# An eight-stage transformer kernel: a new order at the opening of its three attentions, and two heads' logits issued as a pair in every second step

## The chip, the cores and the metric

The kernel runs on one core of a Trainium2 chip. A core has a matrix engine (PE, or TensorE), three engines for elementwise work (DVE or VectorE, ACT or ScalarE, POOL or GpSimd), and queues that start transfers (SP's queue carries the weights here, POOL's the weights of the modulation). Each engine takes its own instructions in order; engines wait for each other on semaphores. The metric is the device time of one execution in microseconds (us).

## The reference

One block and then two layers of another, on x of 256 tokens by 1024 columns. Cut to what matters here:

```python
# first block: a gated attention (8 heads) with a pooling branch, then a convolutional feed-forward
q, k, v, p, g_attn, g_pool = split((rms_norm(x, g) * (1 + scale1) + shift1) @ w_in)
q, k = rms_norm(heads(q)), rms_norm(heads(k))
attn = softmax(q @ k.T * scale + bias, causal) @ v          # per head, 256 x 256
merged = sigmoid(g_attn) * (attn @ w_a) + sigmoid(g_pool) * (pool(p) @ w_p)
x = x + gate1 * (merged @ w_out)
x = x + gate2 * (silu(u_g) * u_v) @ w_down
# second block, two layers: ffn, mixer, ffn; the mixer is swa (window 128, 16 query heads on
# 4 key heads, a sink) in the first layer and fox in the second (16 heads)
F = cumsum(log_sigmoid(h @ w_f + b_f))                      # fox only, per head
s = q @ k.T + F[q] - F[k]                                   # fox only
y = softmax(s, causal) @ v ; x = x + mod * (y @ w_out)
```

`c @ ada_w + ada_b` gives shifts, scales and gates. All of it is in float32.

## The kernel before

There are eight stages in this order: moba, conv, ffn, swa, ffn, ffn, fox, ffn. The three attention stages are moba (8 heads), swa and fox (16 heads each). x stays in the core's memory, 256 tokens as two tiles of 128. The weights stream in over SP's queue as units of 128 x 2048 into a ring of five. A float32 product is made of three passes on PE: a unit arrives raw, ACT copies it to a rounded `hi` (line 535), DVE subtracts to get `lo` (line 968, `split_through` and `split_to` in the code), and PE adds hi with hi, lo with hi and hi with lo. On the side DVE folds the modulation's weights, in pieces that POOL's queue brings in ("pieces", line 926); the tables `PIECES_AT`, `SUMS_AT`, `COLS_AT` and `GATES_AT` say at which unit of weights a piece is loaded and where PE sums it, turns it to a column and turns a gate.

An attention stage has three parts.

- The opening. PE makes q, k, v as blocks of 128 tokens x 512 columns (`block_rows`, lines 1601 to 1603). ACT squares a block, DVE sums it (`block_sums`, 1077), ACT takes the root, DVE scales the block (`block_norm`, 1092, into `std`), PE turns it (`turn_block`, 1615), ACT copies it to QT or KT (`block_evict`, 682). In fox there is a forget chain as well: PE makes the product f, DVE and ACT make a log-sigmoid and its running sum, and a transfer brings the result in as `f_rows`.
- The steps. Step t of `attention_step` has PE issue the logits of head t+1, turn the probabilities of head t-2 (1656) and multiply those of head t-3 by v (1674, 1676). DVE masks the logits and takes their maximum (`max_of`, 1110 and 1111, one `am_done` per head), ACT takes the exponents, DVE divides, PE turns, ACT copies the turned tile (`work`, 716), PE multiplies. After each second head ACT copies the result to `o_hi` (722), DVE subtracts `o_lo` (1129). Between these, PE has rows of blocks that the opening left (`step_rows`), a few products that only keep it busy (`busy`), and from step 10 on units of the output product (`step_out`, 1436 to 1438).
- The rest of the output product.

The order is written out by hand for every engine. So the time at which PE goes on in the steps is set by the semaphore at the head of its queue: what stands behind a waiting instruction waits too. There are two logits banks, used by even and odd heads in turn, which is why the logits of head t+1 wait for the maximum of head t-1.

Of the kernel before, what the change touches and what calls it, by code (L numbers as in the profile page):

```python
# [12 lines left out]
P = 128  # L13
D = 1024
T = 256
# [36 lines left out]
ROWS_FROM = {"swa": 12, "fox": 16}  # L52
ROWS_STEP = {"swa": 2, "fox": 7}
# [21 lines left out]
for s0, kind0 in enumerate(KINDS):  # L75
    w0, n0 = W0[s0], CHUNKS_IN[s0]
    if kind0 in ("conv", "ffn"):

        from0, over = (2, 26) if n0 > 10 else (3, 27)
        turns, at_sums = [], []
        for c0 in range(n0):
            for p0 in range(4 * c0, 4 * c0 + 4):
                u0 = from0 + (p0 * over // (4 * n0) if n0 > 4 else p0)
                if c0 > 2:
                    u0 = max(u0, at_sums[c0 - 3])
                PIECES_AT[w0 + u0] = PIECES_AT.get(w0 + u0, 0) + 1
            u1 = u0 + 2
            if len(at_sums) > 1 and len(turns) < 2 and u1 >= at_sums[-1] + 2:  # L90
                turns.append(u1)
                u1 += 2
            if at_sums:
                u1 = max(u1, at_sums[-1] + 2)
            at_sums.append(u1)
            SUMS_AT[w0 + u1] = 1
            COLS_AT[w0 + min(u1 + 1, 32)] = 1
        turns += [at_sums[-1] + 3 + 3 * i0 for i0 in range(2)][len(turns):]
        GATES_AT[w0 + turns[0]], GATES_AT[w0 + turns[1]] = (s0, 0), (s0, 1)
    elif kind0 == "moba":  # L100
        for u0 in (2, 3, 4, 4, 5, 5, 6, 7, 8, 9, 10, 11, 12, 12, 13, 14, 14, 15, 16, 16, 17, 17, 18, 18):
            PIECES_AT[w0 + u0] = PIECES_AT.get(w0 + u0, 0) + 1
        SUMS_AT.update({w0 + u: 1 for u in (7, 9, 13, 17, 19, 22)})
        COLS_AT.update({w0 + u: 1 for u in (8, 10, 14, 18, 20, 23)})
        GATES_AT[w0 + 15], GATES_AT[w0 + 21] = (s0, 0), (s0, 1)
# [22 lines left out]
def build(nc, a, consts, buckets, out):  # L128
    ctx = ExitStack()
    with ctx:  # L130
# [395 lines left out]
        def _(act):  # L526
# [149 lines left out]

            def block_evict(s, e):
# [87 lines left out]
            modulated(0, 0)  # L765
            modulated(0, 1)
            split_to(1)
# [3 lines left out]
            for s, kind in enumerate(KINDS):  # L771
# [54 lines left out]
                elif kind == "swa":  # L826
# [7 lines left out]
                    gate_copy(s, 1)  # L834
                    block_square(s, 2)
                    block_root(s, 2)
                    block_values(s, 1)
                    block_evict(s, 0)
                    split_through(s, 5)
                    block_evict(s, 1)  # L840
                    block_square(s, 3)
                    block_root(s, 3)
                    block_evict(s, 2)
                    block_evict(s, 3)
                    block_square(s, 4)
                    split_through(s, 6)
                    for t in range(HEADS[kind] + 3):
                        attention_step(s, t)
                        if t == 0:
                            block_root(s, 4)  # L850
                        elif t == 2:
                            block_evict(s, 4)
                            block_square(s, 5)
                        elif t == 3:
                            block_root(s, 5)
                        elif t == 5:
                            block_evict(s, 5)
                        if t in (1, 3, 5, 7):
                            split_through(s, 7 + (t - 1) // 2)
                        elif t == 17:  # L860
                            split_through(s, 11)
                    split_through(s, NUNITS[kind] + 1)
                else:
# [7 lines left out]
                    block_square(s, 2)  # L871
                    block_root(s, 2)
                    block_evict(s, 0)
                    split_through(s, 5)
# [3 lines left out]
                    nc.scalar.activation(fz[:, 3, :], fz[:, 2, :], ACT.Ln, bias=ones[0:16, 0:1]).then_inc(f_ln, 1)  # L878
                    block_evict(s, 1)
                    block_square(s, 3)  # L880
                    block_root(s, 3)
                    split_through(s, 6)
                    block_evict(s, 2)
                    block_values(s, 0)
                    split_through(s, 7)
                    block_evict(s, 3)
# [22 lines left out]
        def _(dve):  # L909
# [331 lines left out]
            split_h(0, 0)  # L1241
            split_h(0, 1)
            split_to(1)
            for s, kind in enumerate(KINDS):
# [9 lines left out]
                elif kind == "moba":  # L1254
# [4 lines left out]
                    block_norm(s, 0)  # L1259
                    split_through(s, 4)  # L1260
                    block_sums(s, 1)
                    block_norm(s, 1)
                    split_through(s, 5)
# [4 lines left out]
                    split_through(s, 6)  # L1268
                    dve.wait_ge(bias_in, 16)
                    for t in range(HEADS[kind] + 3):  # L1270
                        attention_step(s, t)
                        if t in (0, 2, 4, 6, 8):
                            split_through(s, 7 + t // 2)
# [19 lines left out]
                elif kind == "swa":  # L1293
# [3 lines left out]
                    block_sums(s, 1)  # L1297
                    split_through(s, 4)
                    block_norm(s, 1)
# [6 lines left out]
                    for t in range(HEADS[kind] + 3):  # L1306
                        attention_step(s, t)
                        if t in (0, 3):
                            block_sums(s, 4 + t // 3)
                            block_norm(s, 4 + t // 3)  # L1310
# [3 lines left out]
                else:  # L1314
# [3 lines left out]
                    split_through(s, 4)  # L1318
                    block_norm(s, 1)
                    block_sums(s, 2)  # L1320
                    split_through(s, 5)
                    block_norm(s, 2)
# [4 lines left out]
                                                   op0=ALU.mult, op1=ALU.min).then_inc(fz_ready, 1)  # L1327
                    dve.wait_ge(f_ln, 1)
# [6 lines left out]
                    block_sums(s, 3)  # L1335
                    block_norm(s, 3)
# [9 lines left out]
                                            ALU.mult).then_inc(nft_ready, 1)  # L1346
                    split_through(s, 7)
# [13 lines left out]
        def _(pe):  # L1361
# [256 lines left out]
            def step_rows(s, t):  # L1618

                kind = KINDS[s]  # L1620
                first = ROWS_FROM[kind] + ROWS_STEP[kind] * t
                for r in range(first, min(first + ROWS_STEP[kind], 2 * KD * (len(BLOCKS[kind]) - 2))):
                    n = r // KD
                    block_rows(s, 2 + n // 2, n % 2, r % KD, r % KD + 1)

            def logits(s, h):
                n = HEAD0[s] + h
                if n >= 2:
                    pe.wait_ge(am_done, n - 1)
# [4 lines left out]
                if h in (SWITCH, SWITCH + 1) and KINDS[s] == "fox":  # L1634
                    pe.wait_ge(v_ready, V0[s] + 3 + h - SWITCH)
                L, row = logit_bank(h), HD * (h % 2)
                q = QT[row:row + HD, h // 2, :]
                k = (KT[row:row + HD, 4 + h // 4, :] if KINDS[s] == "swa" else KT[row:row + HD, h // 2, :])
                if KINDS[s] != "fox":
                    mm(L[:, 0:P], q[:, 0:P], k[:, 0:P], start=True, stop=True)  # L1640
                    mm(L[:, P:384], q[:, P:T], k, start=True, stop=True).then_inc(qk_done, 1)
                    return

                f_q, f_k = f_rows[row:row + 4, 8 + h // 2, :], f_rows[row:row + 4, h // 2, :]
                mm(L[:, 0:P], q[:, 0:P], k[:, 0:P], start=True, stop=False, skip_group_check=True)
                mm(L[:, 0:P], f_q[:, 0:P], f_k[:, 0:P], start=False, stop=True, skip_group_check=True)
                mm(L[:, P:384], q[:, P:T], k, start=False, stop=False, skip_group_check=True)
                mm(L[:, P:384], f_q[:, P:T], f_k, start=False, stop=True, skip_group_check=True).then_inc(qk_done, 1)
# [30 lines left out]
            def attention_step(s, t):  # L1679
# [4 lines left out]
                if t + 1 < nh:  # L1684
# [112 lines left out]
            for s, kind in enumerate(KINDS):  # L1797
# [43 lines left out]
                else:  # L1841
# [6 lines left out]
                    block_rows(s, 0, 1, 0, KD)  # L1848
                    if kind == "swa":
                        block_rows(s, 1, 1, 0, 4)  # L1850
                        turn_block(s, 0)
                        block_rows(s, 1, 1, 4, KD)
                        turn_block(s, 1)
                        block_rows(s, 2, 0, 0, 6)
                        turn_block(s, 2)
                        block_rows(s, 2, 0, 6, KD)
                        block_rows(s, 2, 1, 0, 4)
                        turn_block(s, 3)
                        steps(s, (2, 5))
# [8 lines left out]
                    ins.then_inc(fl_done, 1)  # L1868
                    block_rows(s, 1, 1, 0, 4)
                    turn_block(s, 0)  # L1870
                    block_rows(s, 1, 1, 4, KD)
                    turn_block(s, 1)
                    block_rows(s, 2, 0, 0, KD)
                    turn_block(s, 2)
                    block_rows(s, 2, 1, 0, 4)
                    turn_block(s, 3)
                    block_rows(s, 2, 1, 4, KD)
# [47 lines left out]
```

## Time and profile before

| | before |
|---|---|
| median of 3 runs | 1499.24 us (1498.57 to 1499.58) |
| the profiled execution | 1496.46 us, its span 1494.7 us |
| PE busy | 1408.8 us, 94% of the span |
| DVE, ACT busy | 1085.8 us and 732.8 us |
| mean granted clock of PE | 0.982 |

The profiled execution is 2.78 us below the median. The clock column of a view is a share of PE's full rate: 1.00 is 2.4 GHz and 0.50 is 1.2 GHz. A wait in square brackets behind an instruction is the idle time of its engine just before it, with the instruction or transfer that ended it.

### The profile page before, as it was taken

The page shows a single profiled execution, that of the slowest core. Times are in us where ns is not written, and L with a number is a line of the kernel's source. Part 1 is how long each engine was busy: PE and PEld are TensorE (multiplying, and loading weights), DVE is VectorE, ACT ScalarE, POOL GpSimd, SP SyncE. Part 2 cuts the span into 40 slices and gives each one's busy share as a digit, 9 for nine tenths or more (in the row PEclk, how much of TensorE's full clock was granted, in tenths as well). Part 3 has the DMA queues.
Part 4 walks back from the last instruction along what each step waited for, and adds up shares of the span by engine and source line. Part 5 has one row for each costly group of instructions (what it writes and reads, how often), then busy time and mean ns, then how long its engine had stood idle before and what let it go on. Part 6 is the DMA issues. An engine that isn't in the chain of part 4 may idle for free.

```text
span 1494.7 us, 18521 instructions
## 1 busy us (share of the span) xinstructions
PE 1408.8 (94%) x7262; PEld 1165.3 (78%) x7262; DVE 1085.8 (73%) x1523; ACT 732.8 (49%) x1036; POOL 140.3 (9%) x199
## 2 busy tenths in 40 slices
PE   2799898999989999988999999999999899999998
PEld 1578888999968888765678887788887676788886
DVE  5857887998988998747478778788877446466444
ACT  3454446444564334667553445643337557554332
POOL 1100100111001221000011110011110100000000
PEclk9899999999999999998999999999999989999999
DMA  9775756877959998440378886688963631475552
GB/s 351 252 221 178 259 180 208 277 266 241 314 161 347 343 355 303 161 167 4 102 242 309 302 294 242 219 302 294 304 235 113 199 113 57 141 253 176 184 183 76
DMA packets 189289, 333.63 MB, mean 223 GB/s; under 512 B 8850, under 2 KB 132478, under 8 KB 188180
## 3 DMA queue, kind: packets, MB, share of 16 engines
q1 hardware_dynamic: 161392, 236.02, 46.9%
q0 software_dynamic: 27232, 96.21, 18.9%
q8 instruction: 58, 0.95, 0.3%
q10 hardware_dynamic: 580, 0.23, 0.1%
q14 instruction: 27, 0.22, 0.0%
HBM read 331.27 MB, written 1.15 MB: 222 GB/s over the span
## 4 chain that ended last, share of the span: by engine, by line
PE 77%; DVE 10%; ACT 5%; DMA 4%; issue 3%; SPq 0%; ACTq 0%; POOL 0%; DVEq 0%; POOLq 0%
PE bank L1473 10%; PE bank L1475 10%; PE bank L1474 10%; PE bank L1436 8%; PE bank L1438 7%; PE bank L1437 7%; DVE lo L968 4%; PE bank L1368 3%; PE bank L1369 3%; PE bank L1370 3%; DMA ada<-in_ada_w 2%; DVE ada_sum L926 2%; PE bank L1601 2%; PE bank L1603 2%; PE bank L1602 2%
## 5 line engine op out<-in xcount | busy, mean ns | idle before, releaser
L968 DVE TENSOR_TENSOR lo<-raw,hi 128x2048 fp32r<-128x2048 f32 x215 | 490.9, 2286 | 83.5 <-ACT hi L535 82.7
L535 ACT ACTIVATE hi<-raw 128x2048 fp32r<-128x2048 f32 x215 | 405.8, 1910 | 31.4 <-DMA raw<-in_w_out 21.1
L1473 PE MATMUL bank<-hi,h_hi 128*128 128x512 f32 x704 | 278.1, 395 | 3.6 <-DVE lo L968 1.9
L1475 PE MATMUL bank<-hi,h_lo 128*128 128x512 f32 x704 | 274.6, 390 | 0.0
L1474 PE MATMUL bank<-lo,h_hi 128*128 128x512 f32 x704 | 274.1, 389 | 0.0
L1436 PE MATMUL bank<-hi,o_hi 128*128 128x512 f32 x504 | 203.7, 404 | 11.6 <-DVE lo L968 9.5
L1438 PE MATMUL bank<-hi,o_lo 128*128 128x512 f32 x504 | 197.3, 391 | 0.0
L1437 PE MATMUL bank<-lo,o_hi 128*128 128x512 f32 x504 | 196.5, 390 | 0.0
L647 ACT ACTIVATE KT<-bank 128x256 f32<-128x256 f32 x88 | 33.8, 384 | 311.9 <-PE bank L1475 311.9
L1473 PEld LDWEIGHTS bank<-hi,h_hi 128*128 128x128 f32 x704 | 132.2, 188 | 33.3 <-DVE lo L968 3.8
L1475 PEld LDWEIGHTS bank<-hi,h_lo 128*128 128x128 f32 x704 | 132.1, 188 | 28.1
L1474 PEld LDWEIGHTS bank<-lo,h_hi 128*128 128x128 f32 x704 | 132.3, 188 | 26.3
L1368 PE MATMUL bank<-h_hi,hi 128*128 128x256 f32 x480 | 138.0, 287 | 2.0 <-DVE lo L968 2.0
L1369 PE MATMUL bank<-h_lo,hi 128*128 128x256 f32 x480 | 135.7, 283 | 0.0
L1370 PE MATMUL bank<-h_hi,lo 128*128 128x256 f32 x480 | 135.7, 283 | 0.0
L926 DVE SCALAR_TENSOR_TENSOR ada_sum<-ada,c_act,ada_sum 128x512 f32<-128x512 f32 x156 | 117.1, 751 | 13.4 <-DMA ada<-in_ada_w 6.8
L1436 PEld LDWEIGHTS bank<-hi,o_hi 128*128 128x128 f32 x504 | 94.7, 188 | 33.7 <-DVE lo L968 12.9
L926 DVE SCALAR_TENSOR_TENSOR ada_sum<-V,c_act,ada_sum 128x512 f32<-128x512 f32 x152 | 113.9, 750 | 4.3 <-DVE ada_sum L926 0.5
L491 POOL DMA_DIRECT2D ada<-in_ada_w x100 | 71.2, 712 | 458.5 <-DVE ada_sum L926 423.5
L491 POOL DMA_DIRECT2D V<-in_ada_w x76 | 54.0, 711 | 618.8 <-DVE ada_sum L926 369.6
L1438 PEld LDWEIGHTS bank<-hi,o_lo 128*128 128x128 f32 x504 | 94.6, 188 | 20.8
L1437 PEld LDWEIGHTS bank<-lo,o_hi 128*128 128x128 f32 x504 | 94.9, 188 | 17.5
(213 smaller groups left out, 2012.6 us busy)
## 6 DMA issues: line engine op xcount, KB each, us to landing
raw<-in_ffn_w SPq DMA_DIRECT2D x176, 512.0 KB, 5.3
ada<-in_ada_w POOLq DMA_DIRECT2D x100, 512.0 KB, 5.7
raw<-in_ffn_w SPq DMA_DIRECT2D x44, 1024.0 KB, 6.5
V<-in_ada_w POOLq DMA_DIRECT2D x76, 512.0 KB, 5.6
raw<-in_w_up SPq DMA_DIRECT2D x22, 1024.0 KB, 5.8
raw<-in_w_in SPq DMA_DIRECT2D x16, 1024.0 KB, 6.9
raw<-in_fox_w_in SPq DMA_DIRECT2D x12, 1024.0 KB, 5.3
raw<-in_w_down SPq DMA_DIRECT2D x11, 1024.0 KB, 6.2
```

The costliest lines, as they stand in the source:

```text
L535: nc.scalar.activation(hi[:, n % NS, :], raw[:, n % NS, :], ACT.Copy).then_inc(hi_ready, 1)
L926: nc.vector.scalar_tensor_tensor(acc, in0=src, scalar=c_act[:, col:col + 1], in1=acc, op0=ALU.mult, op1=ALU.add).then_inc(ada_step, 1)
L968: nc.vector.tensor_tensor(lo[:, n % NS, :], raw[:, n % NS, :], hi[:, n % NS, :].bitcast(F32), ALU.subtract).then_inc(lo_ready, 1)
L1368: mm(outp, wh, xh, start=start, stop=False, skip_group_check=True)
L1369: mm(outp, wh, xl, start=False, stop=False, skip_group_check=True)
L1370: return mm(outp, wl, xh, start=False, stop=stop, skip_group_check=True)
L1436: mm(outp, xk_hi, wh[:, k, cut], start=start, stop=False, skip_group_check=True)
L1437: mm(outp, xk_hi, wl[:, k, cut], start=False, stop=False, skip_group_check=True)
L1438: ins = mm(outp, xk_lo, wh[:, k, cut], start=False, stop=stop, skip_group_check=True)
L1473: mm(bank[:, :], xk_hi, wh[:, i, :], start=k == 0, stop=False, skip_group_check=True)
L1474: mm(bank[:, :], xk_hi, wl[:, i, :], start=False, stop=False, skip_group_check=True)
L1475: ins = mm(bank[:, :], xk_lo, wh[:, i, :], start=False, stop=k == KD - 1, skip_group_check=True)
```

## The change

There are four edits.

1. In the steps, logits are issued only in odd steps (and at t=0), for two heads: head h's and head h+1's products stand in turn. They wait for the maximum of head t, where head t+1's wait was for the maximum of head t-1.
2. Moba's opening: the second unit of weights is split between the two halves of h instead of behind both. Fewer pieces are reduced ahead of the attention: one after each of the first two `block_norm`, one after the split of unit 6, and one in each odd step up to 9. The tables follow.
3. Swa's opening: blocks are turned and copied one block earlier, PE has 18 products fewer before the first logits; the rows left over are 3, 3 and 2 in the first steps, behind the step's turn and values. Blocks 4 and 5 share one ACT root (`block_roots`, step 3), are scaled together in step 4, and are turned in steps 5 and 6. `busy` begins at step 3 instead of 2.
4. Fox's opening: the product f comes right behind the gates' rows and the forget chain comes ahead of the third block's sums and scaling on DVE and ACT. The steps carry 8 rows each in steps 0 to 5, where they carried 7 and the first seven stood ahead of the logits.

```diff
-ROWS_FROM = {"swa": 12, "fox": 16}
-ROWS_STEP = {"swa": 2, "fox": 7}
+ROWS_FROM = {"swa": 8, "fox": 16}
+ROWS_STEP = {"swa": (3, 3, 2), "fox": (8,) * 6}
...
             def logits(s, h):
...
-                    pe.wait_ge(am_done, n - 1)
+                    pe.wait_ge(am_done, n)
...
+                heads = [(logit_bank(i), slice(HD * (i % 2), HD * (i % 2 + 1)), i) for i in (h, h + 1)]
...
+                    for L, rows, i in heads:
+                        mm(L[:, 0:P], q(rows, i, 0), k(rows, i)[:, 0:P], start=True, stop=True)
+                    for L, rows, i in heads:
+                        mm(L[:, P:384], q(rows, i, 1), k(rows, i), start=True, stop=True).then_inc(qk_done, 1)
...
-                if t + 1 < nh:
+                if t % 2 and t + 1 < nh:
                     logits(s, t + 1)
...
                     if t == 0:
-                        step_rows(s, 0)
                         pe.wait_ge(bk_ready, N0[s] + 4)
                     attention_step(s, t)
                     if t in turns:
                         turn_block(s, 4 + turns.index(t))
-                    if t:
-                        step_rows(s, t)
-                    if kind == "swa" and 2 <= t < 9:
+                    step_rows(s, t)
+                    if kind == "swa" and 3 <= t < 9:
                         busy(3)
...
             split_to(0)
             split_h(0, 0)
+            split_to(1)
             split_h(0, 1)
-            split_to(1)
```

On PE, the logits of fox's heads 0 and 1 (banks 0 and 1; `f_rows` products add the forget term to a bank). Before:

```order
L1645 MATMUL bank0<-KT,QT 128x128
L1646 MATMUL bank0<-f_rows_51 128x128
L1647 MATMUL bank0<-KT,QT 128x256
L1648 MATMUL bank0<-f_rows_51 128x256
L1645 MATMUL bank1<-KT,QT 128x128
L1646 MATMUL bank1<-f_rows_51 128x128
L1647 MATMUL bank1<-KT,QT 128x256
L1648 MATMUL bank1<-f_rows_51 128x256
```

After:

```order
L1659 MATMUL bank0<-KT,QT 128x128
L1659 MATMUL bank1<-KT,QT 128x128
L1661 MATMUL bank0<-f_rows_51 128x128
L1661 MATMUL bank1<-f_rows_51 128x128
L1664 MATMUL bank0<-KT,QT 128x256
L1664 MATMUL bank1<-KT,QT 128x256
L1666 MATMUL bank0<-f_rows_51 128x256
L1666 MATMUL bank1<-f_rows_51 128x256
```

The eight products are the same; those of head 1 now stand between those of head 0.

On DVE, moba's opening, from the split of unit 2 on (`ada_sum` rows are pieces; `hstd` and `std` rows are a block's sums, reciprocal and scaling). Before:

```order
L968 TENSOR_TENSOR lo<-raw,hi 128x2048
L926 SCALAR_TENSOR_TENSOR ada_sum<-ada,c_act,ada_sum 128x512 x2
L1077 TENSOR_REDUCE hstd<-sq 128x8
L1085 RECIPROCAL hstd<-hstd 128x8
L1092 TENSOR_TENSOR std<-bank,hstd 128x512
L968 TENSOR_TENSOR lo<-raw,hi 128x2048
L926 SCALAR_TENSOR_TENSOR ada_sum<-ada,c_act,ada_sum 128x512 x4
L1077 TENSOR_REDUCE hstd<-sq 128x8
L1085 RECIPROCAL hstd<-hstd 128x8
L1092 TENSOR_TENSOR std<-bank,hstd 128x512
```

After:

```order
L972 TENSOR_TENSOR lo<-raw,hi 128x2048
L1081 TENSOR_REDUCE hstd<-sq 128x8
L1089 RECIPROCAL hstd<-hstd 128x8
L1096 TENSOR_TENSOR std<-bank,hstd 128x512
L930 SCALAR_TENSOR_TENSOR ada_sum<-ada,c_act,ada_sum 128x512 x2
L972 TENSOR_TENSOR lo<-raw,hi 128x2048
L1081 TENSOR_REDUCE hstd<-sq 128x8
L1089 RECIPROCAL hstd<-hstd 128x8
L1096 TENSOR_TENSOR std<-bank,hstd 128x512
L930 SCALAR_TENSOR_TENSOR ada_sum<-ada,c_act,ada_sum 128x512 x2
```

Six rows of pieces stood ahead of the second block's scaling; two do now, and none ahead of the first block's.

On DVE, fox's opening, from behind the second block's sums (before) or scaling (after) on; the rows on `ada` and `f_parts` of 16x256 are the forget chain. Before:

```order
L968 TENSOR_TENSOR lo<-raw,hi 128x2048
L1085 RECIPROCAL hstd<-hstd 128x8
L1092 TENSOR_TENSOR std<-bank,hstd 128x512
L1077 TENSOR_REDUCE hstd<-sq 128x8
L968 TENSOR_TENSOR lo<-raw,hi 128x2048
L1085 RECIPROCAL hstd<-hstd 128x8
L1092 TENSOR_TENSOR std<-bank,hstd 128x512
L1324 TENSOR_SCALAR ada<-bank,fb 16x256
L1326 SCALAR_TENSOR_TENSOR ada<-ada 16x256
L1329 SCALAR_TENSOR_TENSOR ada<-ada 16x256
L1333 SCALAR_TENSOR_TENSOR ada<-ones,ada 16x256
```

After:

```order
L1330 TENSOR_SCALAR ada<-bank,fb 16x256
L1332 SCALAR_TENSOR_TENSOR ada<-ada 16x256
L972 TENSOR_TENSOR lo<-raw,hi 128x2048
L1336 SCALAR_TENSOR_TENSOR ada<-ada 16x256
L1340 SCALAR_TENSOR_TENSOR ada<-ones,ada 16x256
L1343 CAST f_parts<-ada 16x256
L1345 TENSOR_TENSOR f_parts<-ada,f_parts 16x256
L1347 TENSOR_SCALAR f_parts<-f_parts 16x256
L1350 TENSOR_SCALAR f_parts<-f_parts 16x256
L1081 TENSOR_REDUCE hstd<-sq 128x8
L1089 RECIPROCAL hstd<-hstd 128x8
L1096 TENSOR_TENSOR std<-bank,hstd 128x512
```

The forget chain has moved from behind the third block's scaling to ahead of its sums; one split and a block's sums and scaling no longer stand ahead of it.

## Rows read from the trace of the kernel before

**Rows 1.** The page: busy us, share of the span and instructions per engine.
```profile
PE 1408.8 (94%) x7262; PEld 1165.3 (78%) x7262; DVE 1085.8 (73%) x1523; ACT 732.8 (49%) x1036; POOL 140.3 (9%) x199
```

**Rows 2.** Windows: moba's opening, swa's and fox's steps; length, busy per engine, clock, transfers.
```profile
42.68:90.01 47.33, 40.20 (x160) 31.75 (x160) 32.50 (x39) 21.95 (x29) 5.31 (x8) 0.89 0.69 227
663.84:735.05 71.21, 59.76 (x261) 37.79 (x260) 41.18 (x147) 47.17 (x121) 0.45 (x1) 0.90 0.13 43
```

**Rows 3.** Waits of PE in moba's opening: total us, times, longest.
```profile
PE bank L1615 <- DVE std L1092: 4.7, 2, 2.4
PE bank L1601 <- DVE lo L968: 2.5, 1, 2.5
```

**Rows 4.** Waits of PE in moba's pooling, 137 to 179 us.
```profile
PE bank L1368 <- DVE o_lo L1286: 3.3, 1, 3.3
```

**Rows 5.** Waits of PE in swa's opening and steps, 641 to 736 us.
```profile
PE bank L1656 <- ACT work L716: 5.8, 7, 1.9
PE bank L1640 <- DVE stat L1111: 4.6, 3, 3.2
```

**Rows 6.** Waits of PE in fox's opening and steps, 1153 to 1290 us.
```profile
PE bank L1645 <- DMA f_rows<-forget_rows: 2.1, 1, 2.1
PE bank L1656 <- ACT work L716: 1.4, 3, 0.9
PE bank L1615 <- ACT KT L682: 1.1, 1, 1.1
...
PE bank L1615 <- ACT QT L682: 0.9, 1, 0.9
```

**Rows 7.** Timeline of PE in moba's first steps: start, duration, instruction, count, idle before.
```profile
90.02 0.50 PE L1640 MATMUL bank<-KT,QT 64*128 64x128 f32 x4
...
93.94 0.48 PE L1640 MATMUL bank<-KT,QT 64*128 64x128 f32 x2
...
94.79 0.38 PE L1368 MATMUL bank<-h_hi,hi 128*128 128x256 f32 x1
```

**Rows 8.** Timeline of DVE in moba's first steps.
```profile
93.86 1.53 DVE L926 SCALAR_TENSOR_TENSOR ada_sum<-ada,c_act,ada_sum 128x512 f32<-128x512 f32 x2
...
95.52 0.42 DVE L1111 CUSTOM_DVE_ANT_0 work<-bank,TB 128x256 f32<-128x256 f32 x1
```

**Rows 9.** Timeline of PE at fox's logits: heads 0 and 1, and one head later.
```profile
1189.49 0.63 PE L1645 MATMUL bank<-KT,QT 64*128 64x128 f32 x2 [2.08 <-DMA f_rows<-forget_rows]
...
1192.11 0.79 PE L1645 MATMUL bank<-KT,QT 64*128 64x128 f32 x2
```

**Rows 10.** The same at a single head of fox, and the turn behind it.
```profile
1205.27 0.48 PE L1645 MATMUL bank<-KT,QT 64*128 64x128 f32 x2
...
1206.87 0.33 PE L1656 MATMUL bank<-ident,work 128*128 128x128 f32 x1
```

**Rows 11.** Timeline of PE in a late step of fox.
```profile
1249.97 0.38 PE L1676 MATMUL bank<-work,V 128*64 128x128 f32 x2
1250.28 0.49 PE L1645 MATMUL bank<-KT,QT 64*128 64x128 f32 x2
...
1254.04 0.49 PE L1645 MATMUL bank<-KT,QT 64*128 64x128 f32 x2 [0.56 <-DVE stat L1111]
```

**Rows 12.** Timeline of DVE in fox's step 4.
```profile
1228.68 0.20 DVE L1085 RECIPROCAL hstd<-hstd 128x8 f32<-128x8 f32 x1 [3.85 <-ACT hstd L674]
...
1229.60 2.28 DVE L968 TENSOR_TENSOR lo<-raw,hi 128x2048 fp32r<-128x2048 f32 x1
```

**Rows 13.** Windows: stretches of PE's clock; length, busy per engine, clock, transfers.
```profile
49.59:53.00 3.41, 3.26 (x8) 2.58 (x9) 3.38 (x5) 1.56 (x1) 0.00 (x0) 0.50 0.04 17
...
670.81:681.05 10.24, 9.67 (x28) 6.15 (x28) 9.22 (x27) 7.89 (x22) 0.00 (x0) 0.50 0.21 69
...
1189.64:1203.29 13.65, 13.65 (x31) 8.82 (x32) 8.11 (x21) 7.03 (x15) 0.00 (x0) 0.50 0.11 44
1244.50:1257.00 12.50, 11.73 (x54) 6.99 (x53) 7.43 (x20) 10.17 (x20) 0.00 (x0) 1.00 0.39 138
```

More of the change, by code:

```diff
@@ L100 @@
     elif kind0 == "moba":
-        for u0 in (2, 3, 4, 4, 5, 5, 6, 7, 8, 9, 10, 11, 12, 12, 13, 14, 14, 15, 16, 16, 17, 17, 18, 18):
+        for u0 in (2, 7, 8, 9, 10, 11, 12, 12, 13, 14, 15, 16, 16, 17, 18, 18):
             PIECES_AT[w0 + u0] = PIECES_AT.get(w0 + u0, 0) + 1
-        SUMS_AT.update({w0 + u: 1 for u in (7, 9, 13, 17, 19, 22)})
-        COLS_AT.update({w0 + u: 1 for u in (8, 10, 14, 18, 20, 23)})
-        GATES_AT[w0 + 15], GATES_AT[w0 + 21] = (s0, 0), (s0, 1)
+        SUMS_AT.update({w0 + u: 1 for u in (7, 9, 11, 14, 18, 20)})
+        COLS_AT.update({w0 + u: 1 for u in (8, 10, 12, 15, 19, 21)})
+        GATES_AT[w0 + 16], GATES_AT[w0 + 22] = (s0, 0), (s0, 1)
 C_ADAB, C_N1, C_N2, C_NG2 = 0, 64, 72, 80
@@ L675, in block_root, with block_roots @@
                                      scale=1.0 / HD).then_inc(bstd_ready, 1)
+            def block_roots(s, e):
+                act.wait_ge(bsum_done, N0[s] + e + 2)
+                nc.scalar.activation(hstd[:, :, :], hstd[:, :, :], ACT.Sqrt, bias=eps[:, 0:1],
+                                     scale=1.0 / HD).then_inc(bstd_ready, 2)
             def block_evict(s, e):
@@ L870, in _ @@
                     gate_copy(s, 1)
[L871 to L874, printed above, removed]
                     act.wait_ge(fz_ready, 2)
@@ L878, in _ @@
                     nc.scalar.activation(fz[:, 3, :], fz[:, 2, :], ACT.Ln, bias=ones[0:16, 0:1]).then_inc(f_ln, 1)
+                    block_evict(s, 0)
+                    block_square(s, 2)
+                    split_through(s, 5)
+                    block_root(s, 2)
                     block_evict(s, 1)
@@ L1259, in _ @@
                     block_norm(s, 0)
+                    pieces(1)
                     split_through(s, 4)
@@ L1262, in _ @@
                     block_norm(s, 1)
+                    pieces(1)
                     split_through(s, 5)
@@ L1268, in _ @@
                     split_through(s, 6)
+                    pieces(1)
                     dve.wait_ge(bias_in, 16)
@@ L1271, in _ @@
                         attention_step(s, t)
+                        pieces(int(t in (1, 3, 5, 7, 9)))
                         if t in (0, 2, 4, 6, 8):
@@ L1309, in _ @@
                             block_sums(s, 4 + t // 3)
-                            block_norm(s, 4 + t // 3)
+                        elif t == 4:
+                            block_norm(s, 4)
+                            block_norm(s, 5)
                         if t in (1, 2, 4, 6, 8):
@@ L1346, in _ @@
                                             ALU.mult).then_inc(nft_ready, 1)
+                    block_sums(s, 2)
+                    block_norm(s, 2)
+                    split_through(s, 5)
+                    block_sums(s, 3)
+                    block_norm(s, 3)
                     split_through(s, 7)
@@ L1620, in step_rows @@
                 kind = KINDS[s]
-                first = ROWS_FROM[kind] + ROWS_STEP[kind] * t
-                for r in range(first, min(first + ROWS_STEP[kind], 2 * KD * (len(BLOCKS[kind]) - 2))):
+                first = ROWS_FROM[kind] + sum(ROWS_STEP[kind][:t])
+                for r in range(first, first + sum(ROWS_STEP[kind][t:t + 1])):
                     n = r // KD
@@ L1633, in logits @@
                     pe.wait_ge(bk_ready, N0[s] + len(NORMED[KINDS[s]]))
[L1634 to L1638, printed above, removed]
+                    if KINDS[s] == "fox":
+                        pe.wait_ge(v_ready, V0[s] + 4)
@@ L1639, in logits @@
+                heads = [(logit_bank(i), slice(HD * (i % 2), HD * (i % 2 + 1)), i) for i in (h, h + 1)]
+                q = lambda rows, i, t: QT[rows, i // 2, P * t:P * (t + 1)]
+                k = lambda rows, i: KT[rows, 4 + i // 4, :] if KINDS[s] == "swa" else KT[rows, i // 2, :]
                 if KINDS[s] != "fox":
-                    mm(L[:, 0:P], q[:, 0:P], k[:, 0:P], start=True, stop=True)
-                    mm(L[:, P:384], q[:, P:T], k, start=True, stop=True).then_inc(qk_done, 1)
+                    for L, rows, i in heads:
+                        mm(L[:, 0:P], q(rows, i, 0), k(rows, i)[:, 0:P], start=True, stop=True)
+                    for L, rows, i in heads:
+                        mm(L[:, P:384], q(rows, i, 1), k(rows, i), start=True, stop=True).then_inc(qk_done, 1)
@@ L1642, in logits @@
                     return
[L1644 to L1648, printed above, removed]
+                four = lambda rows: slice(rows.start, rows.start + 4)
@@ new lines, in logits @@
+                for L, rows, i in heads:
+                    mm(L[:, 0:P], q(rows, i, 0), k(rows, i)[:, 0:P], start=True, stop=False, skip_group_check=True)
+                for L, rows, i in heads:
+                    mm(L[:, 0:P], f_rows[four(rows), 8 + i // 2, 0:P], f_rows[four(rows), i // 2, 0:P], start=False,
+                       stop=True, skip_group_check=True)
+                for L, rows, i in heads:
+                    mm(L[:, P:384], q(rows, i, 1), k(rows, i), start=False, stop=False, skip_group_check=True)
@@ L1650, in turn @@
+                for L, rows, i in heads:
+                    mm(L[:, P:384], f_rows[four(rows), 8 + i // 2, P:T], f_rows[four(rows), i // 2, :], start=False,
+                       stop=True, skip_group_check=True).then_inc(qk_done, 1)
             def turn(s, h):
@@ L1847, in _ @@
                     gate_rows(s, 1)
-                    block_rows(s, 0, 1, 0, KD)
                     if kind == "swa":
-                        block_rows(s, 1, 1, 0, 4)
+                        block_rows(s, 0, 1, 0, 4)
                         turn_block(s, 0)
-                        block_rows(s, 1, 1, 4, KD)
+                        block_rows(s, 0, 1, 4, KD)
                         turn_block(s, 1)
-                        block_rows(s, 2, 0, 0, 6)
+                        block_rows(s, 1, 1, 0, 6)
                         turn_block(s, 2)
-                        block_rows(s, 2, 0, 6, KD)
-                        block_rows(s, 2, 1, 0, 4)
+                        block_rows(s, 1, 1, 6, KD)
+                        block_rows(s, 2, 0, 0, 5)
                         turn_block(s, 3)
-                        steps(s, (2, 5))
+                        block_rows(s, 2, 0, 5, KD)
+                        steps(s, (5, 6))
                         continue
@@ L1868, in _ @@
                     ins.then_inc(fl_done, 1)
+                    block_rows(s, 0, 1, 0, 4)
+                    turn_block(s, 0)
+                    block_rows(s, 0, 1, 4, KD)
                     block_rows(s, 1, 1, 0, 4)
-                    turn_block(s, 0)
+                    turn_block(s, 1)
                     block_rows(s, 1, 1, 4, KD)
-                    turn_block(s, 1)
-                    block_rows(s, 2, 0, 0, KD)
                     turn_block(s, 2)
-                    block_rows(s, 2, 1, 0, 4)
+                    block_rows(s, 2, 0, 0, 6)
                     turn_block(s, 3)
-                    block_rows(s, 2, 1, 4, KD)
+                    block_rows(s, 2, 0, 6, KD)
+                    block_rows(s, 2, 1, 0, KD)
                     steps(s, (3, 4, 5, 6))
```

34 lines of the change are left out of this document (13 added, 21 removed).

## The prediction

> **What bounds the kernel now.** I read the page first: PE is busy for 1408.8 of 1494.7 us [rows 1], so only some 80 us of the span can be won back by better order, and anything else must shorten PE's own work. The page's chain that ended last runs mostly over PE too. Next I read the windows of the stretches that the change touches. In moba's opening PE is busy for 40.20 of 47.33 us at a mean clock of 0.89, in swa's steps for 59.76 of 71.21 at 0.90 [rows 2]. So each of these stretches holds two kinds of loss, idle time and time at half clock. Then PE's waits by what ended them [rows 3 to 6], the timelines of PE and DVE around them [rows 7 to 12], and the windows of the clock [rows 13]. In swa and fox neither DVE nor ACT is full; what PE waits for there is a chain of short steps through both, and PE takes its queue in order, so a wait in the logits holds back the turn, the values and the rows behind it.
>
> **Edit 1, the pairs: what they save.** In moba's step 0 two heads' logits are issued one behind the other, and their four first products together last 0.50; those of a single head later last 0.48 and the whole head 0.85 (93.94 to 94.79) [rows 7]. So two heads of 64 rows run beside each other, and a pair saves a head: 0.85. Moba has three such pairs (heads 0 and 1 had it already), -2.55; swa has seven, for which I take the same price, -5.95.
>
> Fox has no such row. Its heads have four products each, two of which take the 4-row `f_rows`; issued head by head they do not overlap (1189.49 to 1192.11 is 2.62 for a head at half clock [rows 9]), and a single head takes 1.60 at full clock (1205.27 to 1206.87 [rows 10]). Product by product in turn, two products of one shape stand beside each other as in moba. I take a head per pair, 8 x 1.60 = -12.8; the bounds are 0 (by rows 9) and -12.8. I choose the upper one because the new order brings the products of 64 rows together in the way that overlaps in rows 7.
>
> The Trainium skill, "TensorEngine Tiling (Array Packing)", Key Properties, says that a change of tiling mode drains TensorE while different tiles can run in parallel. By it a head-by-head order drains between its products, which fits rows 9, and an order in turn would save the 12.8; by rows 9 alone the sum below would be 12.8 higher.
>
> **Edit 1: the wait that it adds.** In an odd step PE now waits for the maximum of head t, where it waited for that of head t-1. Queued behind that wait on PE are the turn, the values and the rows; ACT's copies and DVE's `o_lo` wait for these. The maximum of head t stands on DVE behind the `o_lo` and the split that belong to the step before. How long this takes from the end of the values is seen in a late step of fox: values end at 1250.28, and the next logits that wait for such a maximum start at 1254.04, 3.76 later [rows 11]. Before, PE filled nearly all of this with a head's logits, a turn and values, and waited 0.56 [rows 11]. After, the pair itself stands first, and nothing fills it but what PE has left of the step before. So by hand, step by step, at full clock:
>
> - Moba. At step 1 DVE has a piece (1.53) ahead of the maximum, which ends at 95.94 (95.52 + 0.42) [rows 8], while PE stands at these logits from 93.94 [rows 7]: 2.0. The same at step 5, 2.0, and 0.6 at step 3.
> - Swa. Step 1: 0.6. Step 3: two splits (2 x 2.28, price from [rows 12]) stand ahead of the maximum, and two rows of a block on PE (some 1.4) cover a part: 3.2. Step 5: the chain of 3.76 and the scaling of blocks 4 and 5 ahead of it, twice 0.9 (0.20 and 0.69 of which [rows 12] shows the first): 5.6. Steps 7 and 9: 3.76 less `busy`'s three products of about 0.33 (by the row of one turn [rows 10]): 2.8 each. Step 11: none, the output unit of step 10 covers it. Step 13: 3.76 less the split, 1.5.
> - Fox. Step 4: with eight rows a step, unit 11 is wanted a step earlier. DVE waits 3.85 there for ACT's root, then scales (0.9), then splits unit 11 to 1231.88 (2.28) [rows 12]; that is 7.0 from when DVE is free, of which PE covers about 1.4 by the turn and a pair's remainder: 5.6. This is the one stall that edit 4 makes; the bounds are 3.9 and 7.0. Steps 7, 9 and 13: 4.1 (ACT has a block to copy in between), 3.8, 3.8. Step 11: 0.8.
>
> The bounds of these waits are 0.56 [rows 11], if ACT and DVE come that much sooner, and the values here plus one split each.
>
> **Edits 2 to 4: the waits that go.** Moba's opening loses 4.7 (two waits for `std`: the pieces in front of it have moved) and 2.5 (unit 1's split) [rows 3]; I leave 1.0 of new wait in their place. The pieces move to odd steps, which is the price of 2.0 twice above. In the pooling one piece less stands ahead of the pooled `o_lo`: 1.5 of the 3.3 [rows 4] goes (bounds 0 and 3.3). Moba together: -7.2 + 1.0 + 2.0 + 0.6 + 2.0 - 1.5 = -3.1.
>
> Swa's 5.8 and 4.6 [rows 5] are replaced by 0.6 + 3.2 + 5.6 + 2.8 + 2.8 + 1.5, and 0.9 late in the stage stays: 17.4 against 10.4, +7.0. One set of `busy` less is -1.0 (three products at 0.33).
>
> Fox's opening loses the wait for `f_rows` (2.1) and one of about 1 for QT or KT [rows 6]. The forget chain starts earlier by two blocks of PE's work, so the four transfers land before the logits; the 21 products fewer ahead of the logits come back as rows in the steps. Fox's waits were 6.1 (2.1 + 1.4 + 1.1 + 0.9 [rows 6] + 0.6); they become 5.6 + 4.1 + 3.8 + 3.8 + 0.8, with 0.9 in the opening and 0.9 at the end: 19.9, +13.8. The moved roots, copies and splits cost nothing by themselves: their engines have idle time in these stretches (DVE 41.18 and ACT 47.17 busy of 71.21 [rows 2]). Transfers on SP's and POOL's queues are the same in number; SP's units are wanted up to 10 us earlier in moba, where the transfers' share is 0.69 [rows 2] (32.7 us of work in what becomes some 37 us). That still fits; if it didn't, moba's gain would be halved.
>
> **The clock.** Behind waits PE falls to half clock. There are six such stretches, the first behind the wait of 2.5 in moba, with 3.26 of busy time, the last behind the 2.08 in fox, with 13.65 [rows 9, 13]; their busy time is 38.9, half of which, 19.5, is lost, 3.25 per stretch. All six waits in front of them are changed by the edits, so 19.5 goes. The new waits of 2.8 or more are eight: four in swa, four in fox. At 3.25 each they cost 26.0; moba's two of 2.0 I count at nothing, since of the two waits for `std` [rows 3] only one had a stretch behind it. Net +6.5. The bounds are -19.5 (no new stretch: from 1244.50 to 1257.00, with waits of up to 0.56, the clock stayed at 1.00 [rows 13]) and about +20 (swa's and fox's steps at 0.50 from their first long wait to their last).
>
> The Trainium skill, "TensorE: Matmul & The Clock Gate", Why this matters for your kernels, warns that idle gaps between bursts of matmuls bring the half clock back, which speaks against this change. The rows agree in part: behind a wait in swa it stayed for 10.24 us [rows 13], behind one of the two in moba it did not come.
>
> **The sum.** Waits -3.1 + 7.0 + 13.8 = +17.7; pairs -21.3; `busy` -1.0; clock +6.5. That is +1.9 on the profiled execution: 1496.46 + 1.9 = 1498.4. The median of the runs lies 2.78 above that execution, so 1501.1. Moba should win some 9 us (with two stretches of half clock), fox should lose some 6.
>
> **Rivals.**
>
> - *The clock holds.* The place is PE behind the eight new waits, the price 3.25 each. For it: the last stretch of [rows 13], and one wait of moba without a drop. Against it: the new waits are longer than any that the clock got through there but one. With none followed by half clock the time is 1501.1 - 26.0 = 1475; with half of them 1488. From two of the eight on it comes out faster than before (1.9 + 3 us make 4.9; 4.9 / 3.25 = 1.5). Chance 0.25.
> - *Fox's products in turn do not run beside each other.* For it: rows 9. The pairs then save 8.5 instead of 21.3: 1514. Chance 0.11.
> - *Half clock through the steps.* The waits come every second step, so PE may stay at 0.50 from one to the next. For it: 13.65 us at a stretch in fox [rows 13]. It adds up to 13: 1514. Chance 0.13.
> - *Moba's weights come too late* for the shorter opening: 5 lost, 1506. Chance 0.05. Little speaks for it by the share of 0.69.
>
> **How the numbers follow.** The forecast has 0.46; its own range, by the bounds of the waits and by one or two stretches more or fewer, is 1494 to 1509. A difference under 0.2%, 3.0 us, can't be told from none for this kernel. The forecast's range reaches below 1496.2 with 0.09, lies within 3.0 of 1499.24 with 0.22 and above with 0.15. Faster: 0.25 + 0.09 = 0.34. Same: 0.22. Slower: 0.15 + 0.11 + 0.13 + 0.05 = 0.44. The range for 8 in 10 leaves out the end of the first rival and the upper parts of the second and third: 1485 to 1514.
>
> **What would show it.** In the profile after: moba's first logits some 10 us earlier than 90.02, with no wait for `std`; the fox pair's eight products in about 1.6 us; the wait for `f_rows` gone; in swa and fox a wait of 3 to 6 us for `stat` in odd steps, and in fox one for unit 11's `lo` in step 4; half clock behind most of them. I am wrong if these waits are under 2 us (DVE reaches the maximum sooner than my hand schedule has it), if they leave the clock alone, or if the pair takes two heads' time.

## The result, and the profile after

The changed kernel takes 1493.52 us (median of 6 runs, 1489.49 to 1494.43) against 1499.41 before (6 runs, 1498.11 to 1500.88). The ratio is 0.9955, with a 95% interval from 0.9941 to 0.9969: 0.45% faster. The forecast was 1501.1, a change too small to tell. The range (1485 to 1514) holds the time; the forecast of a change too small to tell does not hold, as the whole interval lies on the faster side. The profiled execution after took 1494.22 us, 2.2 less than the one before; its span is 1492.4.

First the stretches, as in [rows 2]: moba's opening up to its first logits, and the steps of swa and of fox, each to the end of its stage (length, busy time of each engine, clock, transfers).

```profile
43.20:80.34 37.14, 37.14 (x161) 30.22 (x161) 27.97 (x33) 20.33 (x28) 2.85 (x4) 0.93 0.73 235
648.81:734.03 85.22, 67.88 (x311) 45.15 (x311) 46.57 (x153) 48.53 (x128) 1.42 (x2) 0.88 0.17 54
1171.77:1292.73 120.96, 102.16 (x453) 71.80 (x453) 53.86 (x147) 66.72 (x132) 1.45 (x2) 0.84 0.26 87
```

Moba's opening is 10.2 shorter, and PE has no idle time left in it; the waits of [rows 3] are gone. Up to the end of the stage, swa's steps took 79.5 before and fox's 105.8; in both the idle time has grown.

The waits of PE answer to [rows 3 to 6]: in moba from its first logits to the end of the pooling, in swa from its opening on, in fox from its opening on (total, times, longest).

```profile
PE bank L1652 <- DVE stat L1115: 4.3, 3, 1.8
PE bank L1378 <- DVE lo L972: 2.3, 1, 2.3
```

```profile
PE bank L1652 <- DVE stat L1115: 15.4, 5, 4.7
...
PE bank L1675 <- ACT work L723: 0.9, 1, 0.9
```

```profile
PE bank L1659 <- DVE stat L1115: 7.9, 3, 3.8
PE bank L1611 <- DVE lo L972: 5.2, 1, 5.2
PE bank L1659 <- ACT V L701: 3.7, 1, 3.7
...
PE bank L1675 <- ACT work L723: 0.9, 1, 0.9
PE bank L1625 <- DVE std L1096: 0.6, 1, 0.6
```

What was many short waits for turned tiles (`work`) is now a few long ones in front of the pairs (`stat`, the maximum). The wait for `f_rows` is gone, the one for unit 11's `lo` has come.

The first pair of fox, product by product in turn, answers to [rows 9, 10]:

```profile
1171.77 0.49 PE L1659 MATMUL bank<-KT,QT 64*128 64x128 f32 x4
1172.20 0.33 PE L1661 MATMUL bank<-f_rows 4*128 4x128 f32 x2
1172.45 0.70 PE L1664 MATMUL bank<-KT,QT 64*128 64x256 f32 x4
1173.09 0.38 PE L1666 MATMUL bank<-f_rows 4*128 4x256 f32 x2
1173.40 0.50 PE L1611 MATMUL bank<-hi,h_hi 128*128 128x512 f32 x1
```

Two heads take 1.63 (1171.77 to 1173.40), what one head took before.

And the clock, as in [rows 13]: the first and last stretch at half clock between swa's first wait and its last, and the three of fox.

```profile
659.22:666.05 6.83, 6.12 (x22) 3.69 (x22) 3.58 (x17) 4.75 (x9) 0.00 (x0) 0.50 0.36 115
...
707.01:710.42 3.41, 3.41 (x9) 2.30 (x9) 1.55 (x8) 0.43 (x1) 0.00 (x0) 0.50 0.00 0
1208.77:1215.59 6.82, 4.70 (x11) 3.77 (x12) 3.84 (x9) 1.61 (x5) 0.00 (x0) 0.50 0.00 0
1229.25:1249.73 20.48, 15.58 (x54) 8.80 (x55) 9.88 (x32) 11.51 (x25) 0.00 (x0) 0.50 0.03 11
1259.97:1270.21 10.24, 9.37 (x29) 6.27 (x30) 2.71 (x15) 1.48 (x5) 0.00 (x0) 0.50 0.00 0
```

Swa has five such stretches where it had two; fox spends 37.5 us at half clock where it spent 13.65. Behind each of the eight waits of 2.9 us or more in swa and fox, PE was at half clock, and so it was behind swa's last, of 1.6.

Where the time went in the two profiled executions: each stage's length, split into idle time of PE, time lost to half clock (half of the busy time in it) and the rest, which is work at full clock. All are differences after less before, in us.

| | length | idle | half clock | work |
|---|---|---|---|---|
| moba, opening | -10.2 | -7.1 | -2.6 | -0.5 |
| moba, the rest | -2.8 | +1.7 | -1.1 | -3.4 |
| conv | +1.5 | 0.0 | +1.7 | -0.2 |
| swa | +1.7 | +5.9 | +3.3 | -7.6 |
| fox | +6.7 | +12.4 | +8.0 | -13.7 |
| outside these (start, feed-forwards) | +0.8 | +0.3 | +0.7 | -0.2 |

### The profile page after: what moved, and what is told of

Same layout as the page of the kernel before. It is cut to its first block, busy times and chain, and to the rows that moved or that the text cites. A ratio compares the mean times of both kernels' runs of the same rounds, so it can differ in the third digit from the quotient of the medians.

```text
span 1492.4 us, 18510 instructions
## 1 busy us (share of the span) xinstructions
PE 1393.4 (93%) x7259; PEld 1156.3 (77%) x7259; DVE 1086.2 (73%) x1523; ACT 731.6 (49%) x1033; POOL 140.7 (9%) x199
## 4 chain that ended last, share of the span: by engine, by line
PE 81%; DVE 10%; ACT 4%; issue 2%; DMA 2%; SPq 0%; ACTq 0%; DVEq 0%
PE bank L1483 10%; PE bank L1485 10%; PE bank L1484 10%; PE bank L1446 8%; PE bank L1448 7%; PE bank L1447 7%; DVE lo L972 4%; PE bank L1378 4%; PE bank L1379 4%; PE bank L1380 4%; PE bank L1611 3%; PE bank L1612 2%; PE bank L1613 2%; PE bank L1693 2%; DMA TB<-in_ada_w 2%
## 5 line engine op out<-in xcount | busy, mean ns | idle before, releaser
L1446 PE MATMUL bank<-hi,o_hi 128*128 128x512 f32 x504 | 205.5, 408 | 11.6 <-DVE lo L972 9.5
L1446 PEld LDWEIGHTS bank<-hi,o_hi 128*128 128x128 f32 x504 | 95.6, 190 | 34.5 <-DVE lo L972 12.8
```

The lines of the kernel that those rows point to most:

```text
L1446: mm(outp, xk_hi, wh[:, k, cut], start=start, stop=False, skip_group_check=True)
```

## The experiments

Times are medians. Kernels that ran at different times are compared by their ratios to the kernel before; 0.1% is 1.5 us.

**The kernel before, again.**

> The kernel before, unchanged, profiled once more. Theory 1 (the profiled execution of before was a lucky one: its stretches of half clock lay well): its span is 1496.5 to 1499 and the stretches of half clock behind the same waits are other ones or of other lengths, with 18 to 25 us lost in them. Theory 2 (a fixed offset between a profiled and an unprofiled execution): span again 1494.7 within 0.3, the same stretches.

The execution took 1496.52, its span was 1494.7 as before. But its parts were others. The clock was 0.988 on the mean where it had been 0.982; half clock cost 15.9 (22.1 in the first profile), and moba's first product came at 44.38, not at 42.68. Two of its stretches, in fox and in swa:

```profile
1193.73:1200.56 6.83, 6.83 (x16) 4.55 (x16) 6.76 (x17) 5.05 (x11) 0.00 (x0) 0.50 0.00 0
674.91:681.74 6.83, 6.14 (x17) 3.46 (x16) 6.69 (x19) 4.95 (x15) 0.00 (x0) 0.50 0.00 0
```

Fox's stretch behind the wait for `f_rows` is 6.83 here and was 13.65, swa's first is 6.83 and was 10.24 [rows 13], from the same program. So neither expectation holds as written: the same span, from other parts. What follows is that one profile's half clock is one draw. Over the whole span this profile has 2.3 us more idle time, 6.2 less lost to half clock and 3.9 more work than the first one, from the same program; differences of that size in the table above can be the draw. The eleven runs of before beside this profile spread from 1494.16 to 1503.17. Over all profiles of this study the profiled execution lies between 2.8 below its kernel's median and 1.5 above; there is no constant offset.

**The openings without the pairs.** The change with the old `logits` and the old condition:

```diff
-                if t % 2 and t + 1 < nh:
+                if t + 1 < nh:
                     logits(s, t + 1)
```

> All of the change but the pairs: each step issues the logits of one head, with the old wait. Theory 1 (the openings earn the gain, the pairs give some of it back in waits and clock): moba's opening keeps its 10 us, fox's opening loses its wait and its stretch of half clock, unit 11 still stalls fox's step 4 by some 5; no wait of 3 us in the other odd steps: 1480 to 1489. Theory 2 (the pairs earn it): 1493 to 1500.

1486.59 (ratio 0.9928, 0.9908 to 0.9948): theory 1. Without the pairs the kernel is some 4 faster than with them (0.9928 against 0.9955; the two intervals just overlap). Moba keeps its gain, swa gains 6.6 in length, and fox loses: its opening is 8.3 shorter, and the steps 17.8 longer, of which 4.5 is work moved there, 7.6 idle time and 5.7 half clock. The wait in step 4 is there without the pairs too:

```profile
1204.46 0.80 PE L1611 MATMUL bank<-hi,h_hi 128*128 128x512 f32 x1 [5.21 <-DVE lo L972]
```

It is not fox's dearest here: behind a wait of 3.2 for `stat` at 1225.11 stands a stretch of 20.48 at half clock, all of it busy, which costs 10.2.

**The pairs without the openings.** The kernel before with edit 1:

> The kernel before with the pairs alone, and the openings of before. Theory 1: some 23 us of products saved, waits of about 3 to 4 us in the odd steps of swa and fox and half clock behind most of them take back more than that: 1500 to 1512. Theory 2: the work saved outweighs them: 1486 to 1496.

1516.52 (ratio 1.0125, 1.0101 to 1.0148), 19 slower and beyond what theory 1 expected. The work does go down, by 24.2 in the three attentions, but the idle time rises by 27 and half clock by 17. The longest waits of PE in swa and in fox:

```profile
PE bank L1642 <- DVE stat L1111: 19.0, 6, 6.6
```

```profile
PE bank L1649 <- DVE stat L1111: 14.8, 4, 3.8
```

**Moba's opening alone.** The kernel before with edit 2:

> The kernel before with the second edit alone (moba's opening). Theory 1 (nearly all of what the openings earn is moba's, and fox's opening loses again in step 4 what it wins): 1484 to 1489, 10 to 13 under the kernel before. Theory 2 (swa's and fox's openings share in the 11 that all three earn): 1489 to 1495.

1481.18 (ratio 0.9886, 0.9868 to 0.9905), 17 faster: more than either expectation, and 6 faster than all the openings together (0.9886 against 0.9928). In the profile, moba's opening is 9.7 shorter and the rest of moba 5.9, with no stretch at half clock in the latter (the last number but two):

```profile
43.48:81.15 37.67, 37.66 (x160) 30.58 (x160) 27.98 (x33) 20.44 (x28) 3.19 (x5) 0.92 0.71 230
81.15:206.90 125.75, 123.45 (x894) 112.56 (x894) 108.36 (x192) 61.38 (x91) 14.21 (x20) 1.00 0.70 229
```

Of the 16.0 that this profile is shorter than the first one of before, 15.5 lie in moba; fox's steps are 2.9 shorter too, though nothing of them was changed: their stretch behind the wait for `f_rows` is 6.83 here, as in the second profile of before.

So edit 2 is most of the gain, and what the other edits do together takes 10 of it back (0.9955 against 0.9886). By the medians the openings of swa and fox together take back 6 of these (0.9928 against 0.9886) and the pairs 4; by the profile without the pairs, swa's stage gains 6.6 and fox's loses 9.5. Edits 3 and 4 were not run one by one.

**Fox's pair head by head.** The changed kernel, with the loop over heads outside the four products; the waits stay:

```diff
                 for L, rows, i in heads:
                     mm(L[:, 0:P], q(rows, i, 0), k(rows, i)[:, 0:P], ...)
-                for L, rows, i in heads:
                     mm(L[:, 0:P], f_rows[four(rows), 8 + i // 2, 0:P], ...)
...
```

> The changed kernel with the pair of fox's heads issued head by head, four products each, with the same wait. Theory 1 (only the order in turn lets two heads run beside each other): a pair takes 3.2 instead of 1.6, eight pairs, 12 to 13 slower than the changed kernel, less what the following waits shrink: 1500 to 1508. Theory 2 (the pairs overlap in either order, and the wait or the bank decides): 1492 to 1496.

1514.05 (ratio 1.0108, 1.0088 to 1.0129), 23 slower than the changed kernel, beyond theory 1's range. The first pair:

```profile
1172.24 0.48 PE L1659 MATMUL bank<-KT,QT 64*128 64x128 f32 x2
...
1173.84 0.48 PE L1659 MATMUL bank<-KT,QT 64*128 64x128 f32 x2
...
1175.44 0.50 PE L1611 MATMUL bank<-hi,h_hi 128*128 128x512 f32 x1
```

3.20 for two heads, where the order in turn took 1.63. In fox the work grows by 11.6, as the term of the forecast has it (12.8), the idle time by 0.2, and half clock by 7.2; the half clock is what the expectation lacked. The Trainium skill, "TensorEngine Tiling (Array Packing)", Key Properties, has different tiles run in parallel and a change of tiling mode drain the engine. The trace agrees with the first: the same products take 3.20 in the one order and 1.63 in the other. The drain by itself no run here shows.

**The waits filled.** The changed kernel with products ahead of the pairs that only keep PE busy; their result is not used:

```diff
+                    busy({"swa": {3: 9, 5: 14, 7: 9, 9: 9}, "fox": {7: 11, 9: 11}}[kind].get(t, 0))
                     attention_step(s, t)
```

> The changed kernel with idle-time products on PE ahead of the pairs: 9, 14, 9 and 9 in swa's steps 3, 5, 7 and 9 and 11 each in fox's steps 7 and 9, about as long as the waits there; they add nothing to a result. Theory 1 (the half clock follows the waits, and costs some 10 us in swa and fox beside them): the half clock of these places goes, 6 to 15 faster than the changed kernel: 1479 to 1488. Rival (half clock comes anyway, or the products only add their own time): 1492 to 1505.

1482.65 (ratio 0.9892, 0.9874 to 0.9911): theory 1. Sixty-three products more make the kernel 9 faster (0.9892 against 0.9955). Swa's steps, and the waits in them, answer to the lines of the changed kernel above:

```profile
648.66:727.06 78.40, 69.95 (x352) 49.32 (x352) 46.57 (x153) 48.52 (x128) 1.41 (x2) 0.98 0.19 58
```

```profile
PE bank L1652 <- DVE stat L1115: 6.5, 5, 2.5
```

Swa is 6.8 shorter at a clock of 0.98 instead of 0.88: half clock costs 1.7 there now, where it cost 9.9. So in these steps half clock does follow the waits. Not only the profiled execution shows it: the mean granted clock of the runs was 0.974 to 0.980 in the changed kernel and is 0.984 to 0.990 here. The Trainium skill, "TensorE: Matmul & The Clock Gate", Why this matters for your kernels, warns that idle gaps between bursts of matmuls bring the half clock back; this pair of runs agrees, by the 9.9 and the 1.7.

**The maximum taken early.** The changed kernel; on DVE each odd head's maximum moves one step forward, ahead of `o_lo` and the split:

```diff
-                if t < nh:
+                if t == 0:
+                    max_of(s, 0)
+                    max_of(s, 1)
+                elif t % 2 == 0 and t < nh:
                     max_of(s, t)
                 if 0 <= t - 1 < nh:
                     normalise(s, t - 1)
+                if t and t % 2 == 0 and t < nh:
+                    max_of(s, t + 1)
```

> The changed kernel, with one edit on DVE: in each even step the maximum of the next odd head is taken ahead of o_lo and of the split of a unit instead of behind them. Theory 1 (a pair waits because that maximum stands behind o_lo and a split): the waits of 1.6 to 3.8 us of steps 7, 9 and 13 in swa and fox go under 1 and most of the half clock there goes with them: 1465 to 1480. Rival (the pair would wait as long for ACT's exponents and turned tiles, so that the place of the wait alone changes): 1488 to 1496.

1463.56 (ratio 0.9776, 0.9752 to 0.9799): 27 faster than the changed kernel, a little beyond theory 1. Swa's and fox's waits:

```profile
PE bank L1680 <- ACT work L723: 5.4, 4, 3.6
PE bank L1657 <- DVE stat L1115: 1.8, 3, 0.8
```

```profile
PE bank L1616 <- DVE lo L972: 5.2, 1, 5.2
PE bank L1664 <- ACT V L701: 3.7, 1, 3.7
```

The waits for `stat` fall from 15.4 to 1.8 in swa and out of fox's list. In swa one of 3.6 for a turned tile takes the place of one, so the rival has a part of it, a small one; the kernel without the pairs waits 3.42 for a turned tile there too (at 664.91), so that wait does not need the pairs. Moba's waits for `stat` (4.3 in the changed kernel) go as well. The same move without the pairs was not run, so how much of the 27 it would earn there is not shown.

**And unit 11 first.** The same kernel, on DVE in fox's step 4:

```diff
+                        if t == 4:
+                            split_through(s, 11)
                         if 2 <= t < 6:
                             block_sums(s, t + 2)
                             block_norm(s, t + 2)
```

> The kernel with the early maximum, and on DVE in fox's step 4 the split of unit 11 ahead of block 6's sums and scaling instead of behind them. Theory 1 (the wait of 5.2 in fox's step 4 is that split standing behind a scaling that waits 3.85 for ACT): the wait and the half clock behind it go, 5 to 9 faster than the early maximum alone: 1455 to 1459. Rival (the later scaling makes the next turn wait as long): 1461 to 1465.

1455.87 (ratio 0.9711, 0.9690 to 0.9732): theory 1, 10 faster than the early maximum alone (0.9711 against 0.9776). This is the fastest version, 42 under the kernel before on the same chip (1498.3). On DVE the split now comes in time that it had spent waiting for ACT's root:

```profile
1184.67 2.28 DVE L972 TENSOR_TENSOR lo<-raw,hi 128x2048 fp32r<-128x2048 f32 x1
1186.87 0.68 DVE L1081 TENSOR_REDUCE hstd<-sq 128x8 f32<-128x512 f32 x1
1188.99 0.20 DVE L1089 RECIPROCAL hstd<-hstd 128x8 f32<-128x8 f32 x1 [1.45 <-ACT hstd L675]
```

The scaling waits 1.45 for the root where it waited 3.85 in the changed kernel (at 1207.64), and PE's wait of 5.2 is gone from the list. Fox's longest wait is now the one for ACT's `V`, whose removal was not tried:

```profile
PE bank L1666 <- ACT V L701: 3.7, 1, 3.7
```

The stretch at half clock behind this wait is 6.83 here and was 17.07 with the early maximum alone, with the same wait of 3.7; so a part of the gain in the profile can be the draw.

## Why the prediction was wrong

In the main its mechanism held: the waits of the steps stand where it put them, with half clock behind the long ones, and the pairs overlap. What failed are sizes (us):

| term of the forecast | forecast | measured | difference |
|---|---|---|---|
| waits of PE | +17.7 | +12.9 | -4.8 |
| pairs, with `busy` | -22.3 | -25.2 | -2.9 |
| clock | +6.5 | +10.2 | +3.7 |
| from the profiled execution to the median | +2.78 | -0.7 | -3.5 |

The largest error is the term of the waits, and none of the four alone makes the miss. The clock's error hid a part of the others, by luck; 7.6 were left. Against the second profile of the kernel before, the first three terms come out at +10.0, -26.1 and +16.4, so how the miss is shared among them depends on the draw.

- **The waits of single steps: right in place, mostly right in size.** Fox's step 4: 5.6 forecast, 5.2 measured. Steps 7, 9, 11 and 13: 4.1, 3.8, 0.8, 3.8 forecast; 3.7, 3.7, 0.4, 3.8 measured. Swa: 0.6, 3.2, 5.6, 2.8, 2.8, 1.5 forecast; 0, 3.0, 4.7, 3.1, 2.9, 1.6 measured. Moba's steps 1, 3 and 5: 2.0, 0.6, 2.0 forecast; 1.7, 0.8, 1.8 measured. The forecast left 1.0 of new wait in moba's opening, where there is none. In the pooling all of the 3.3 went, where 1.5 had been forecast, and one of 2.3 for a unit's `lo` came, which the forecast did not have. Small errors, nearly all in one direction, add up to the 4.8.
- **The pairs: the mechanism right, the size a little low.** The -25.2 is the work of moba, swa and fox in the table. Without the openings the pairs save 24.2, about 1.0 in moba and swa (0.85 forecast) and 1.76 in fox (1.60). The choice of the upper bound in fox was right: head by head costs 11.6 more.
- **The clock: right in sign, wrong in where.** The +10.2 is over the whole span. All six old stretches were to go, at 3.25 each; but one in conv (1.7) came, which is in all seven profiles of kernels with edit 2 (1.5 to 1.7) and in none of the three without; moba's pairs brought one that I had counted at nothing, and a new stretch in fox goes on for 20.48. Swa's stretches on the other hand cost 2.0 each. A mean price per stretch was too coarse, and as the second profile of before shows, it came from one draw: 22.1 lost there, 15.9 in the next.
- **The step to the median: "The median of the runs lies 2.78 above that execution, so 1501.1".** On the profiled execution the sum gave 1498.36 against a measured 1494.22: 4.1 of the 7.6 of the miss. The other 3.5 is this step. After, the median is 0.7 below the profiled execution, whose clock (0.975) is among the lowest of its six runs (0.974 to 0.980); before, it was 2.78 above. I carried a chance of one execution over as if it belonged to the kernel.
- **By stage the text contradicts its own sum.** It says that moba should win some 9 and fox lose some 6. The terms add up to -15.4 for moba, +6.6 for swa and +10.8 for fox. Measured: -13.0, +1.7 and +6.7. Edit 2 by itself is -17.5 by the terms (-7.2, +1.0, -1.5 and three stretches at 3.25) and was measured at -17.1 by the medians, -15.5 in moba by the profile. So the gain was in the terms of the forecast; what hid it were swa and fox, each some 4 to 5 too dear.
- **The rivals.** None came true as told. The clock did not hold behind any of the eight new waits. Fox's pairs do overlap. Half clock through the steps came in fox in part (37.5 us of it), not in swa. Moba's weights were not late: the opening runs without a wait.

What stays open is why a wait is followed by 3.41 us of half clock in one execution and by more in another; the runs show that it is so, not by what it is set.

## What to carry to other kernels

In this kernel, issuing two heads together saved 24 us of products and cost more than that in waits and clock, until the one instruction that the pair waits for was moved ahead of work that was wanted later; look for what stands in front of a wait's releaser on its engine before giving up on the merge. An edit that pulls work earlier (eight rows a step instead of seven) also pulls forward the date at which its operands are wanted: check the split of each unit against it. When the time differs by less than the spread of single executions, a sum that is exact for one profile can still miss the sign, so take the clock's part from two or three profiles.

## What the runs showed of the hardware that was not expected

- Work that does nothing made the kernel faster: 63 products more, 9 us less. The two profiles lost 32.3 and 12.1 us to half clock; 15.7 of the difference lie in swa and fox, where the products stand, and 4.1 ahead of moba's first logits, where the edit changes nothing.
- The same program lost 22.1 and 15.9 us to half clock in two executions of the same span, with stretches of 13.65 and 6.83 behind the same wait.
- Two heads' products of 64 and 4 rows took 3.20 us head by head and 1.63 in turn, with the same products and operands.
